# A hybrid attention block on eight cores: the projection front reordered per tile of x, latents scaled out of PSUM, weights in contiguous blocks, the last output tile in halves

**Trace summary.** How to read it: one execution, slowest core, us unless ns; L and a number is a source line. 1 busy time by engine, 2 the same in 40 slices (tenths; PEclk the granted TensorE clock), 3 DMA queues, 4 the chain that set the end, 5 groups by cost and what they waited for, 6 DMA issues and landing times.

```text
span 793.0 us, 12488 instructions; the slowest of 8 cores (786.3 to 793.0 us)
## 1 busy us (share of the span) xinstructions
PE 727.4 (92%) x3888; PEld 354.8 (45%) x3888; DVE 406.8 (51%) x646; ACT 444.1 (56%) x814; POOL 111.7 (14%) x146
## 2 busy tenths in 40 slices
PE   1588888999999999999999999899999999999996
PEld 0334433544444444443335666544444444444442
DVE  4568866535525422256665888732222333333676
ACT  4667637888878888856676777632222211111544
POOL 3063424000000000000001333315100310000000
PEclk9889989999999999999999999999999999999999
DMA  9933626200000000070014000387630300000696
GB/s 174 206 106 109 79 42 102 41 1 15 1 14 1 1 2 1 1 107 0 1 20 88 1 2 2 55 162 130 107 54 1 54 1 0 1 1 1 200 301 242
DMA packets 31391, 48.10 MB, mean 61 GB/s; under 512 B 6608, under 2 KB 23888, under 8 KB 31328
## 3 DMA queue, kind: packets, MB, share of 16 engines
q0 software_dynamic: 22000, 19.47, 17.3%
q1 hardware_dynamic: 9328, 27.84, 11.6%
HBM read 56.80 MB, written 8.39 MB: 82 GB/s over the span
## 4 chain that ended last, share of the span: by engine, by line
PE 79%; ACT 7%; issue 5%; DVE 3%; DMA 3%; POOL 1%; ACTq 0%; DVEq 0%; POOLq 0%
PE psum L930 14%; PE psum L859 9%; PE psum L940 7%; PE psum L925 7%; PE psum L843 7%; PE psum L813 6%; PE psum L831 6%; PE psum L750 6%; PE psum L919 4%; PE psum L717 3%; DMA arena<-w_ukv 2%; PE psum L850 2%; ACT arena L1013 1%; POOL arena L616 1%; ACT arena L976 1%
## 5 line engine op out<-in xcount | busy, mean ns | idle before, releaser
L1013 ACT ACTIVATE arena<-psum 128x1024 bf16<-128x1024 f32 (+1 forms) x160 | 145.6, 935 | 31.2 <-PE psum L813 16.8
L1103 ACT ACTIVATE arena<-psum 128x512 f32<-128x512 f32 x64 | 38.2, 597 | 156.7 <-PE psum L930 156.7
L930 PE MATMUL psum<-arena 128*128 128x512 bf16 x512 | 121.0, 379 | 0.0
L813 PE MATMUL psum<-arena 96*128 96x512 bf16 (+1 forms) x320 | 89.1, 347 | 4.0 <-ACT arena L1013 3.5
L859 PE MATMUL psum<-arena 128*128 128x512 bf16 x384 | 89.0, 379 | 1.3 <-ACT arena L1069 1.3
L831 PE MATMUL psum<-arena 128*128 128x512 bf16 (+1 forms) x320 | 84.7, 346 | 3.9 <-DVE arena L1253 3.6
L930 PEld LDWEIGHTS psum<-arena 128*128 128x128 bf16 x512 | 50.1, 98 | 60.4
L750 PE MATMUL psum<-arena 128*128 128x512 bf16 x256 | 74.0, 378 | 0.4 <-DVE arena L1183 0.4
L925 PE MATMUL psum<-arena 128*128 128x512 bf16 x256 | 60.5, 379 | 0.0
L843 PE MATMUL psum<-arena 128*128 128x512 bf16 x256 | 58.2, 380 | 0.0
L1343 DVE SCALAR_TENSOR_TENSOR arena<-arena,psum 128x512 bf16<-128x512 f32 x32 | 22.0, 687 | 68.9 <-ACT arena L1103 68.9
(11 more groups left out here) (146 smaller groups left out, 1129.6 us busy)
## 6 DMA issues: line engine op xcount, KB each, us to landing
arena<-x SPq DMA_DIRECT2D x32, 512.0 KB, 6.6
arena<-w_in POOLq DMA_DIRECT2D x11, 1024.0 KB, 11.1
out<-arena SPq DMA_DIRECT2D x16, 512.0 KB, 3.7
arena<-w_proj_gla POOLq DMA_DIRECT2D x2, 1024.0 KB, 15.6
arena<-w_out POOLq DMA_DIRECT2D x2, 1024.0 KB, 10.4
arena<-w_proj_mla POOLq DMA_DIRECT2D x1, 1024.0 KB, 12.4
arena<-w_in POOLq DMA_DIRECT2D x3, 256.0 KB, 16.4
arena<-arena SPq DMA_DIRECT2D x12, 64.0 KB, 2.4
```

The costliest lines, as they stand in the source:

```text
L813: mm = engine.matmul(bank(b + m)[:, n0:512], lhsT=Kall[0:96, i, kt * 128:(kt + 1) * 128], rhs=Qall[0:96, i, c * 512 + n0:(c + 1) * 512], s ...
L930: mm = engine.matmul(bank(b), lhsT=wg[:, kc, cols], rhs=hT[:, kc, sl], start=(kc == 0), stop=(kc == 7))
L1013: engine.activation(out=PT[u % NPT][:, :, n0:512], in_=bank2(b)[:, :, n0:512], func=AF.Exp, scale=SCALE).then_inc(B.drained[b], 1)
L1103: engine.activation(out=yt[n % 2], in_=bank(b), func=AF.Tanh, scale=0.5).then_inc(B.drained[b], 1)
```

**Timings so far.**

| what | value |
|---|---|
| median of 3 executions | 792.5 us (791.92 to 793.23) |
| the profiled execution, its own time | 794.51 us |
| its span, slowest core (of 786.3 to 793.0 us) | 793.0 us |
| PE busy | 727.4 us, 92% |
| ACT busy | 444.1 us, 56% |
| DVE busy | 406.8 us, 51% |
| POOL busy | 111.7 us, 14% |
| mean granted TensorE clock, per core | 0.983 to 0.990 |

**Computes.**

```python
def reference(x, ...):
    cos, sin = rope_tables(positions)
    h = rmsnorm(x, g_in)
    proj = h @ w_in
    (c_q, c_kv, k_r, z_mla, q_g, k_g, v_g, a_lr, z_gla, gate_mla, gate_gla) = split(proj)
    # MLA: latents c_q (384) and c_kv (256), 8 heads of 64 + 32 rotary, value 64
    q  = rmsnorm(c_q, g_q) @ w_uq              # rotary on the last 32 of each head
    kv = rmsnorm(c_kv, g_kv) @ w_ukv           # k_nope and v; k_r, rotated, is shared by the heads
    y_mla = (causal_attention(q, k, v) * silu(z_mla)) @ w_proj_mla
    # GLA: 4 heads of 128 (keys) and 256 (values), gate from a_lr (rank 16)
    y_gla = (rmsnorm(gla_chunked(q_g, k_g, v_g, log_a), g_gla) * silu(z_gla)) @ w_proj_gla
    merged = sigmoid(gate_mla) * y_mla + sigmoid(gate_gla) * y_gla
    return rmsnorm(x + merged @ w_out, g_final)
```

**Modification.**

- The order of the front: the scaling of x (`xn`) is a step of its own, and is placed one tile ahead; the copy `xc` follows its transposes at once; a tile's `xs` comes behind the quarter. The quarters are cut differently. The sine activations come behind the first tiles' squares, in two halves.
- The statistics of x: ScalarE only squares and sums; POOL computes mean, epsilon and the power -0.5, in place of ScalarE's Ln and Exp.
- The latents stay in five PSUM banks, one for each group, until their norm is known, and VectorE multiplies them out of PSUM into `cqT` and `ckvT`. Before, they were copied to SBUF (by VectorE and ScalarE), and then multiplied there by POOL (c_q) and VectorE (c_kv). The transposes of x have one bank in place of two.
- The gains on `wuq` and `wukv`, and the last subtraction and addition of the rotated q, go from POOL to VectorE; the eviction of the front's q and v goes from VectorE to ScalarE.
- The weights come from DRAM in blocks laid out per partition by the host, so that each row of a transfer is contiguous. `wuq` and `wukv` are asked for at tile 2 without a wait for VectorE.
- The last output tile: sum of squares, scaling and store go by halves of 512 columns.

The diff, cut to its core:

```diff
@@ -102,29 +106,27 @@
 def order_front():
+
     def quarters(c):
-        q0 = group(("lat", c, 0)) + group(("lat", c, 1)) + [("ones", c, 0)]
+        q0 = group(("lat", c, 0))
         if c > 0:
             q0 += group(("k", 0, c - 1)) + group(("v", 0, c - 1))
-        q0 += group(("lat", c, 2))
-        q1 = [("ones", c, 1)] + group(("sm", c)) + [("ones", c, 2)] + group(("lat", c, 3))
-        q2 = group(("lat", c, 4)) + [("ones", c, 3)]
-        q3 = [("ones", c, 4)]
-        if c < 3:
-            q2 += group(("X1", c)) + group(("X2", c))
-            q3 += group(("q", 0, c))
+        q0 += group(("lat", c, 1)) + [("ones", c, 0)]
+        q1 = group(("lat", c, 2)) + [("ones", c, 1)] + group(("lat", c, 3))
+        q2 = [("ones", c, 2)] + group(("lat", c, 4)) + [("ones", c, 3)] + group(("sm", c)) + [("ones", c, 4)]
+        q3 = group(("q", 0, c)) + group(("X1", c)) + group(("X2", c)) if c < 3 else []
         return [q0, q1, q2, q3]
-    out = [("rtr", 0, 0), ("rtr", 0, 1), ("xs", 0), ("xs", 1)]
+    beside = {0: [("sin", 1)], 1: [("rtr", 0, 0), ("rtr", 0, 1)],
+              2: [("rtr", 1, 0), ("rtr", 1, 1), ("rtr", 2, 0), ("rtr", 2, 1)], 3: [("rtr", 3, 0), ("rtr", 3, 1)]}
+    out = [("xs", 0), ("xn", 0), ("xs", 1), ("sin", 0)]
     for t in range(NT):
+        if t + 1 < NT:
+            out.append(("xn", t + 1))
+        out += [("xt", t), ("xc", t)]
+        out += quarters(t // 4 - 1)[t % 4] if t >= 4 else beside[t]
         if t + 2 < NT:
             out.append(("xs", t + 2))
-        out.append(("xt", t))
-        if t >= 4:
-            out += quarters(t // 4 - 1)[t % 4]
-        elif t < 3:
-            out += [("rtr", t + 1, 0), ("rtr", t + 1, 1)]
-        out.append(("xc", t))
     for part in quarters(3):
         out += part
...
         p, c, hh, k = UN[u]
         return k == 2 * c + 1
-    n_lat = n_misc = 0
+    n_misc = 0
     for st in FRONT + ATTN:
         if st[0] == "xt":
-            B.take(st, 2 + st[1] % 2)
+            B.take(st, 2)
         elif st[0] == "rtr":
             B.take(st, n_misc % 2)
             n_misc += 1
-        elif st[0] == "ones" and st[2] in (2, 4):
-            B.take(st, 7)
+        elif st[0] == "ones" and st[2] in (0, 3):
+            B.take(("norm",) + (st[1], (2, 4)[st[2] // 3]), n_misc % 2)
+            n_misc += 1
         elif st[0] == "F" and st[2] == 0:
-            if st[1][0] in ("lat", "sm"):
-                B.take(st[1], 4 + n_lat % 3)
-                n_lat += 1
+            if st[1][0] == "lat":
...
     n_loads = [0] * 5
     W = {}
-    def load(name, slot, dram, c0, ncols, kcn, after):
+    def load(name, slot, after, kcn=8):
         n_loads[slot] += 1
-        W[name] = (slot, n_loads[slot], r3(slots[slot][:, 0:kcn * ncols], kcn), k3(dram)[:, :, c0:c0 + ncols], after)
-
...
+                continue
             engine.dma_start(out=out_d[t * 128:(t + 1) * 128, :], in_=oout[t % 2]).then_inc(d_out[t % 2], 16)
             u = t + NXB
             if u < NT:
                 engine.dma_start(out=xf[u % NXB], in_=x_d[u * 128:(u + 1) * 128, :]).then_inc(d_xf[u % NXB], 16)
         for k in range(2):
-            e.wait_ge(d_out[k], 16 * (NT // 2))
+            e.wait_ge(d_out[k], 16 * (NT // 2 + k))
...
         engine.memset(sign_t, 1.0).then_inc(g_const, 1)
         e.wait_ge(g_const, 22)
         engine.memset(sign_t[0:16, :], -1.0).then_inc(g_const, 1)
-        engine.dma_start(out=wckv, in_=k3(win_d)[:, :, C_CKV:C_CKV + 256]).then_inc(d_ckv, 16)
         engine.memset(V[0][:, :, 64:128], 1.0).then_inc(g_vones, 1)
-        def rotate(c):
-            sl = slice(c * 512, (c + 1) * 512)
-            e.wait_ge(*drained(("X1", c)))
-            e.wait_ge(*drained(("X2", c)))
-            TT(out=QR[0][:, sl], in0=ropet[0], in1=ropet[1], op=ALU.subtract).then_inc(g_qr, 1)
-            TT(out=QR[1][:, sl], in0=ropet[2], in1=ropet[3], op=ALU.add).then_inc(g_qr, 1)
-
         for st in FRONT:
-            if st == ("xt", 4):
-                e.wait_ge(v_xn, 4)
-                engine.dma_start(out=wuq, in_=k3(wuq_d)).then_inc(d_wuq, 16)
-                engine.dma_start(out=wukv, in_=k3(wukv_d)).then_inc(d_wukv, 16)
-            elif st == ("ones", 0, 1):
-
-                e.wait_ge(d_small, 32)
...
-                e.wait_ge(d_wuq, 16)
-                TT(out=wuq, in0=wuq, in1=gq_t.unsqueeze(2).to_broadcast([128, 3, 768]), op=ALU.mult).then_inc(g_w, 1)
-                e.wait_ge(d_wukv, 16)
-                TT(out=wukv, in0=wukv, in1=gkv_t.unsqueeze(2).to_broadcast([128, 2, 1024]), op=ALU.mult).then_inc(g_w, 1)
-            elif st == ("xt", 12):
-                e.wait_ge(v_xn, 12)
+            if st == ("xt", 0):
+
+                engine.dma_start(out=slots[1][:, 0:2048], in_=wckv_d).then_inc(d_ckv, 16)
+                engine.dma_start(out=slots[1][:, 2048:3072], in_=wsm_d).then_inc(d_sm, 16)
+            elif st == ("xt", 2):
+                engine.dma_start(out=wuq, in_=r3(wuq_d, 3)).then_inc(d_wuq, 16)
+                engine.dma_start(out=wukv, in_=r3(wukv_d, 2)).then_inc(d_wukv, 16)
+            elif st == ("xt", 11):
                 load_slot("qg")
                 load_slot("kg")
-            elif st[0] == "ones" and st[2] == 2:
-                _, c, _ = st
-                e.wait_ge(a_lrs, 2 * c + 1)
-                for j in range(3):
-                    e.wait_ge(*drained(("lat", c, j)))
-                    sl = cqT[:, j, c * 512:(c + 1) * 512]
-                    TT(out=sl, in0=sl, in1=rtmp[1], op=ALU.mult).then_inc(g_lq, 1)
-            elif st[0] == "F" and st[1][0] == "X2" and st[2] == 2:
-                rotate(st[1][1])
+            elif st[0] == "xs":
+
+                t = st[1]
+                ss, ms, rs = (st0[:, 3 * t + k:3 * t + k + 1] for k in range(3))
+                e.wait_ge(a_xss, t + 1)
+                engine.tensor_scalar(out=ms, in0=ss, scalar1=1.0 / D, scalar2=EPS, op0=ALU.mult, op1=ALU.add).then_inc(g_xms, 1)
+                e.wait_ge(g_xms, t + 1)
+                TT(out=rs, in0=ms, in1=mhalf[:, 0:1], op=ALU.pow).then_inc(g_xrs, 1)
         e.wait_ge(v_kr, 4)
-        e.wait_ge(*full(("ones", 3, 4)))
-        e.wait_ge(v_lkv, 8)
-        e.wait_ge(g_lq, 12)
+        e.wait_ge(*full(("norm", 3, 4)))
+        for j in range(5):
+            e.wait_ge(*drained(("lat", 3, j)))
         engine.memset(V[1][:, :, 64:128], 1.0).then_inc(g_vones, 1)
         load_slot("vg0")
         load_slot("vg1")
...
@@ -952,24 +948,23 @@
         def evacuated(key):
             e.wait_ge(*drained(key))
-
-        e.wait_ge(v_ang, 11)
-        for idx in range(2):
-            src = r3(ang[1][:, idx * 256:(idx + 1) * 256], NT).unsqueeze(2).to_broadcast([128, NT, 8, 16])
-            engine.activation(out=rep[idx].rearrange("p (t h f) -> p t h f", t=NT, h=8), in_=src, func=AF.Sin).then_inc(a_sin, 1)
         e.wait_ge(v_const, 4)
         e.wait_ge(g_const, 23)
         n_sq = 0
         for st in FRONT:
             if st[0] == "xs":
                 t = st[1]
-                ss, ln, rs = (st0[:, 3 * t + k:3 * t + k + 1] for k in range(3))
                 e.wait_ge(d_xs[t % NXB], 16 * (t // NXB + 1))
-                engine.activation(out=junk, in_=xs[t % NXB], func=AF.Square, accum_out=ss).then_inc(a_xss, 1)
-                e.wait_ge(a_xss, t + 1)
-                engine.activation(out=ln, in_=ss, func=AF.Ln, scale=1.0 / D, bias=eps_t).then_inc(a_xln, 1)
-                e.wait_ge(a_xln, t + 1)
-                engine.activation(out=rs, in_=ln, func=AF.Exp, scale=-0.5).then_inc(a_xrs, 1)
+                e.wait_ge(a_xss, t)
+                engine.activation(out=junk, in_=xs[t % NXB], func=AF.Square, accum_out=st0[:, 3 * t:3 * t + 1]).then_inc(a_xss, 1)
+            elif st[0] == "sin":
+
+                e.wait_ge(v_ang, 11)
+                half = st[1]
+                for idx in range(2):
+                    src = r3(ang[1][:, idx * 256 + half * 128:idx * 256 + half * 128 + 128], 8).unsqueeze(2).to_broadcast([128, 8, 8, 16])
+                    dst = rep[idx][:, half * 1024:(half + 1) * 1024].rearrange("p (t h f) -> p t h f", t=8, h=8)
+                    engine.activation(out=dst, in_=src, func=AF.Sin).then_inc(a_sin, 1)
             elif st[0] == "xc":
                 t = st[1]
...
                         e.wait_ge(p_ones, 3 * cc + (0, 1, 1, 2, 2)[jj] + 1)
                 engine.activation(out=sq[n_sq % 4], in_=bank(b), func=AF.Square).then_inc(a_sq, 1)
                 n_sq += 1
-                if j >= 3:
-                    engine.activation(out=ckvT[:, j - 3, c * 512:(c + 1) * 512], in_=bank(b), func=AF.Copy).then_inc(B.drained[b], 1)
             elif st[0] == "ones" and st[2] in (2, 4):
                 _, c, j = st
-                b = filled(st)
+                b = filled(("norm", c, j))
                 i = 0 if j == 2 else 2
                 engine.activation(out=rtmp[i], in_=bank(b), func=AF.Ln, scale=1.0 / (384.0 if j == 2 else 256.0), bias=eps_t).then_inc(B.drained[b], 1)
```

(156 more changed lines are left out.)

63 lines of the change are left out of this document (32 added, 31 removed).

**Forecast.** TensorE, starved in the front and busy nearly all the time behind it, was taken to carry any earlier front to the end; 5 + 5 + 8 + 2 - 1 + 0.9, about 20 us, gave 772.5 us, between 764 and 784.

**Outcome.** New time over old: 0.994, so faster.

The changed kernel takes 788.8 us (median of 5; 787.25 to 789.55) against 793.2 us, a ratio of 0.994 (95% interval 0.992 to 0.996). That is 4.4 us, about a fifth of the 20 us that were forecast, and outside the range.

What follows compares the result with a forecast made beforehand.

Steps and rivals of the forecast that it cites:

- Head: Head of the first tiles: the sines and ScalarE's Ln and Exp leave it, saving 5 us.
- Weights in contiguous rows: Before the first latents: earlier weights, gains no longer holding POOL; first chunk's latents near 30 us, not 40; 5 us more.
- POOL's scaling replaced by products out of PSUM: Front, four chunks: POOL's 4.4 us becomes evictions straight out of PSUM, 2 us each after overlap, 8 us saved.
- VectorE's new work and the single bank for the transposes: Front: VectorE takes over gains and rotation, one PSUM bank for transposes adds small waits; 1 us taken off for both.
- The sign of a slower end: VectorE, in series with five unbuffered latent banks, limits the front; each chunk 5 us longer, about 803 us; slower: 0.03.
- Clock: A denser TensorE should regain some of the clock (0.83 from 100 to 120 us), 2 us saved.
- The last tile by halves: Last output tile: halves hide about half of 1.16 us squaring and part of 1.28 us scaling and the store; 0.9 us.

**Why the prediction was wrong.**

**The main cause.** The change was forecast to save 20 us and saved 4.4 (forecast 772.5 us, from 792.5; measured 788.8, from 793.2). In the front TensorE still stands still for 18.8 us between the first latent matmul and the first attention score, where it stood still for 16.9: the waits for POOL went, and waits for VectorE took their place. Sorted by the engine that ended TensorE's idle times in this stretch (those above 0.15 us, mean of the eight cores), POOL's went from 8.3 us to 0 and VectorE's from 0.6 to 8.7 us, while ScalarE's stayed (6.0 and 5.8 us). The waits of TensorE on core 3, of the kernel before (37 to 123 us) and then of the changed one (31 to 111 us); in total, times, longest. L724 and L719 are X1 and X2, L717 and L711 the latents and the rotary key, L780 the ones, L768 the transposes of x:

```profile
PE psum L724 <- POOL arena L616: 8.7, 3, 4.0
PE psum L717 <- ACT arena L976: 6.7, 4, 2.1
PE psum L730 <- DVE arena L1169: 0.2, 1, 0.2
```

```profile
PE psum L719 <- DVE arena L1267: 3.6, 3, 1.2
PE psum L711 <- ACT arena L988: 3.4, 3, 1.9
PE psum L780 <- DVE arena L1209: 2.9, 3, 1.2
PE psum L768 <- DVE arena L1236: 2.7, 3, 1.2
```

VectorE now takes its work behind each chunk's norm in one row: the products of the latents, the rotary key, the scaling of x, the rotation of q. Busy times on core 3, of the kernel before from 57 to 69 us, then of the changed kernel from 66 to 78 us and over the whole stretch:

```profile
57.00:69.00 12.00, 10.43 (x64) 5.48 (x62) 11.69 (x14) 5.16 (x10) 3.84 (x2) 0.89 0.37 99
```

```profile
core 3: us, PE busy (x) PEld busy (x) DVE busy (x) ACT busy (x) POOL busy (x), PEclk, DMA share, GB/s
66.00:78.00 12.00, 7.66 (x46) 3.37 (x45) 11.00 (x16) 8.42 (x14) 3.63 (x7) 1.00 0.42 90
...
31.00:111.00 80.00, 63.32 (x368) 29.70 (x369) 51.89 (x74) 49.61 (x79) 10.35 (x24) 1.00 0.43 99
```

VectorE is busy for 11.0 of 12 us there, but only for 52 of 80 us over the whole stretch: its mean load hides this. A full VectorE is not enough to make a wait, though. In the kernel before it is busy for 11.7 of the 12 us, and TensorE does not wait for it once in them. What differs is that TensorE's next steps now need what stands late in VectorE's list: the bank of the rotary key (L1267), the bank of k (L1209), the next tile's scaling (L1236).

How far VectorE's work carries the waits, five runs say:

- Four of the six operations of q's rotation left out: VectorE's busy time in the stretch fell from 51.0 to 44.4 us, and the stall by 3.2 us, to 15.6.
- The squares of x taken over 64 of 1024 columns, which lightens ScalarE: the stall fell by 0.9 us and the loss to the lower clock by 2.1.
- X1 and X2 in the PSUM banks of two latent groups: their whole stall (6.2 us) went, and the total stayed at 18.3 us, for the wait moved to the scaling of the next tile.
- That scaling put ahead as well: the total was 18.8 us. On core 2, TensorE waited 5.2 us in all for the next chunk's second latent group, whose bank X2 now held.
- The same four operations left out on top of these two changes: 13.3 us, 5.5 less. This also frees the latents' banks earlier, and the run does not part the two effects.

So banks and order only move the waits, and less work on VectorE makes them smaller. No run gave the moved work back to POOL: that it is this work, and not VectorE's old work in the new order, is not shown. What makes up the last 13.3 us stays open; 3.6 us of them on core 0 are waits for ScalarE to read the norm's sum of squares.

The steps of the forecast, one by one:

- **Head, 5 us for the sines and the statistics: the mechanism was right, the size was not the sum's.** The first transposes come 8.5 us earlier (21.0 to 12.5 us). The first latent matmul comes 5.7 us earlier in all (36.0 to 30.3): in the chain of core 1, a transfer of x that lands at 19.2 us now holds the third tile.
- **Weights in contiguous rows, another 5 us before the first latents: wrong place.** The latents were to start near 30 us in place of near 40. They do start at 30.3 us, but before it was 36.0 us in the mean and 37.3 on the slowest core, so the 10 us were not there to gain. With the new order and the old row layout the first latent matmul came at 28.9 us, no later than with blocks (30.3). The blocks pay later: w_uq and w_ukv land in 10.6 and 14.8 us, with the row layout in 22.7 and 26.0, which is worth 4.1 us at the first score. So the two head terms, 10 us, measured 5.7.
- **POOL's scaling replaced by products out of PSUM, 8 us: this is the step that failed.** The sum took 2 us for each of four chunks. But only three chunks have X1 and X2 behind them, and the whole stall before these was 8.8 us, so that the 8 us assumed that nothing else would hold them. It fell to 6.2 us, 2.6 us less, since X1 and X2 now wait for VectorE and ScalarE to free a shared bank. The stall before the latents fell by 1.8 us; those before the transposes, q and the ones rose by 2.6, 1.6 and 1.1 us, and those before k and v by 0.9.
- **VectorE's new work and the single bank for the transposes, a charge of 1 us: far too small.** It stood beside VectorE's load before, 17.3 of 20 us, and was not worked out from it. VectorE's busy time in the stretch even fell, from 61 to 51 us, and yet TensorE's waits for it rose from 0.6 to 8.7 us: what counts is when the work comes and what stands behind it. The single bank costs little: with x scaled two tiles ahead and the same one bank, the stall before the transposes was 0.2 us.
- **The sign of a slower end, VectorE as the front's limit with each chunk 5 us longer: right in kind, not in size.** VectorE is what TensorE now waits for most, but the stretch became 2.7 us shorter, and not longer.
- **Clock, 2 us: too small in the front, and partly given back.** At the lower level the stretch loses 2.6 us in place of 7.2, a gain of 4.6. This gain is larger than the whole shortening of the stretch (2.7 us). Right behind the first score, five of the eight cores now run at the lower level for 3.4 to 6.8 us, which costs 1.4 us in the mean.
- **The last tile by halves, 0.9 us: right.** From the last matmul to the end it is 6.5 us in place of 7.3, 0.8 us less.

Three costs stood in no term:

- **Attention's start, 1.2 us of stall.** The first exponential waits for VectorE's last latent products, which stand in the list behind four operations for the rotary key. ScalarE's timeline, core 1 of the changed kernel, its first exponentials (in brackets the idle time before them and what ended it):

```profile
114.74 1.51 ACT L1020 ACTIVATE arena<-psum 128x1024 bf16<-128x1024 f32 x2 [2.90 <-DVE arena L1252]
```
- **A table load of ScalarE, moved into the stretch.** Each kernel loads ScalarE's activation tables twice in the front, 1.28 us each time. Before, both loads came ahead of the first transposes (11.5 and 17.6 us on core 3). Now the first logarithm is that of the first chunk's norm, and the second load stands in front of it, while TensorE waits for that logarithm. ScalarE and then TensorE, core 3 of the changed kernel:

```profile
42.10 1.28 ACT L988 ACT_TABLE_LOAD   x1
```

```profile
44.23 1.89 PE L711 MATMUL psum<-arena 128*128 128x512 bf16 x8 [1.87 <-ACT arena L988]
```

  So up to 1.3 of these 1.9 us are the load's; no run took it out.
- **A collision at the merge, 3.0 us of the time.** The block of w_proj_gla lands earlier as a contiguous block, and on two cores POOL then begins its gains (10.9 us) just as VectorE does the last product of the attention output with silu(z_mla). That product took 4.28 us in place of 0.42, TensorE waited 5.3 us in place of 1.4, and from inside that wait on its clock was at the lower level for 6.8 us, on these two cores alone. With the gains held back until the product was done, the kernel took 785.8 us, and all cores came to the merge alike. With the row layout there was no collision either, but the front was 4.1 us slower: 789.8 us. So the blocks' gain in the front was nearly all spent on the slowest core by a collision that the same blocks brought about.

The Trainium skill, page "SBUF — State Buffer", section "Who interferes with whom", says that a VectorE instruction with two SBUF inputs contends with a GpSimd instruction that reads SBUF, and that the order of issue decides which of the two blocks. The trace agrees that these two meet (both inputs of the product lie in SBUF, and so does what POOL reads). It differs on the order: by its record the product began 0.26 us before POOL's operation, and yet it was the one that grew, while POOL's two operations kept their 10.87 us.

The account of the mean core closes: head 5.7, stretch 2.7, tail 0.8, less 2.5 for attention's start, 1.0 and 0.5 for collision and clock at the merge (6 us on two of eight cores), and 0.1 elsewhere, is 5.1 us, against 5.2 between the ends (789.0 and 783.8).

**What to carry to other kernels.**

When work is moved off a waiting path onto an engine with room, look at the few microseconds where the work lands, in the list's order, and at what the next engine needs from behind it, and not at the mean load over the stage. A wait that ends last is often one of a row: before counting its length as a gain, name the next wait behind it. And what a faster transfer releases must be followed too: on eight cores one collision on a single core is the time of the kernel.

**What the runs showed of the hardware.**

- Two instructions that each take 0.42 us and 5.4 us alone, on VectorE and GpSimd, cost ten times the shorter one when they met: 4.28 us against 0.42. It struck cores 1 and 5 in the changed kernel and, in the two kernels with lighter VectorE or ScalarE and no order between these instructions, cores 2, 3 and 6 and cores 0 and 3, always with 4.28 us; it struck none in the six profiles in which the GpSimd one had to wait.
- A wait of 5.3 us on TensorE (525.1 to 530.4 us on core 1) went with 6.8 us at the lower clock level from 527.3 us on (mean granted clock 0.93 from 500 to 550 us on that core); on the cores that waited 1.4 us at the same place the clock stayed at 1.00. It is not always as long: on one core of the kernel with short squares the same wait went with 3.4 us.
- The cores of one execution differ by their own short stays at the lower level: 0 to 17 us of it in the changed kernel ahead of the tail. These stays alone do not order the ends: the core with none ends at 781.6 us, the one with 17.1 us at 782.5, and the two latest (786.1 and 788.0 us) are those of the collision.
